# Three norms of a two-block transformer kernel: the low halves of x move from VectorE to GpSimd, and VectorE's order in the double norm is new

## The chip, the cores and the metric

The kernel runs on one core of a Trainium2 chip. The metric is device time in microseconds (us) of one execution of the whole program; a comparison goes by the median of several executions. The kernel before takes 3246.33 us (median of 3 runs, 3245.72 to 3248.89).

## The reference, cut to what matters

256 tokens of width 2048 in float32 go through two blocks, one after the other:

```python
# first block: two layers, each a mixer and an MLP
x = layer_norm(alpha * x + pool_mixer(x), g, b)            # "mix0"
x = layer_norm(alpha * x + mlp(x), g, b)                   # "mlp0"
x = layer_norm(alpha * x + dilated_attention(x), g, b)     # "mix1": the second mixing norm
x = layer_norm(alpha * x + mlp(x), g, b)                   # "mlp1"
# second block: one layer
hn = rmsnorm(x, attn_norm_w)                               # "attn2": directly behind mlp1, the double norm
h = x + concat(rmsnorm(ssm(hn)), rmsnorm(mla(hn))) @ w_out
h = h + conv_ffn(rmsnorm(h, ffn_norm_w))                   # "ffn2": the last norm in front of a product
return rmsnorm(h, final_norm_w)
```

Every product of an activation with a weight matrix is computed from two halves of each float32 operand: the high half is the value rounded to the matmul's input type (fp32r), the low half is value minus high half. A product is then the sum of three: high by high, high by low, low by high.

## The kernel before, in words

**Weights.** All weights are packed into chunks of 128x2048 float32 (1 MB), four chunks to a "quad". SyncE loads a chunk to `raw`, ScalarE copies it to `whi` (`hi1`, L599, 1.9 us), VectorE computes `wlo = raw - whi` (`lo1`, L1174, 2.3 us), TensorE uses both. Each of `raw`, `whi`, `wlo` has four slots, so a slot's next chunk waits for the last use of the one before it. Counting semaphores link them: `landed`, `hi_ready`, `lo_ready`, `chunk_used`.

**Norms.** Tokens lie on partitions in `resid` (two halves of 128 tokens, `tt` = 0 and 1, each 2048 wide). At a norm, VectorE adds the last partial sums out of PSUM (`add_half`, L1217), takes statistics (L1223, L1236), ScalarE takes the square root (`row_sqrt`, L640; `square_root`, L934), VectorE takes its reciprocal (L1247) and scales the rows in four blocks of 512 (`normalise`, L1258 in place, L1256 into `xn`). TensorE transposes each block (`turn_x`, L2195). ScalarE then makes a *piece* of 4x128 features by 128 tokens (`x_piece`): four scaled copies out of PSUM into `y_x` (L653 or L655) and the high half into `xhi` (L658), and increments `norm_hi`. The low half of the piece is `x_low` (L1261 to L1265), until now always on VectorE: it waits for `norm_hi`, computes `xlo = y_x - xhi` on 128x512 elements and increments `norm_lo`. A norm has eight pieces, (tt, p) = (0, 0) to (0, 3), then (1, 0) to (1, 3). `y_x` has room for four of them: piece (1, p) on ScalarE waits until x_low of (0, p) is done.

**Who reads the low halves.** TensorE goes on with `rows_first` (L2106 high by high, L2109 low weight, L2112 low half of x, L2122 low weight for tt = 0). For tt = 0 it takes L2106 and then L2112 for each piece p; L2112 waits for `norm_lo` of its piece. Behind piece (0, 2) it transposes the rows of tt = 1 (L2195). After (0, 3) come four groups of L2122, one per weight chunk, each waiting for `lo_ready` of its chunk; then tt = 1, three groups of four matmuls for each piece. SyncE's queue waits for the eighth `norm_lo` of attn2 before it loads the tables of the scan, and for that of ffn2 before the final gain and later weights.

**Order on VectorE.** It is written by hand. In `tail` (mix1, ffn2) the x_low calls stand between the last adds, the second `normalise` and the weight chunks: x_low (0, 3), then `lo1` of chunks 1 to 3, then x_low (1, 0) to (1, 3). The double norm is written out at L1655 to L1682: statistics of mlp1, `gain_rows_of` (L1646), `bias_rows_of` (L1652), then scaling for attn2.

**GpSimd** is idle at the three norms: it has finished the powers of the scan's factors (L465 to L468) and waits for `state_copied` of the scan, whose steps (L412 to L458) follow the double norm. Its last work is four squarings (L2037) ahead of ffn2. Each engine runs its instructions in the order of the program.

Of the kernel before, what the change touches and what calls it, by code (L numbers as in the profile page):

```python
# [13 lines left out]
F32 = mybir.dt.float32  # L14
F32R = mybir.dt.float32r
I32 = mybir.dt.int32
ALU = mybir.AluOpType
# [3 lines left out]
P = 128  # L21
# [6 lines left out]
SLOTS = 4  # L28
# [70 lines left out]
LO0, _l = {}, 0  # L99
for _name, _n in (("mix0", 8), ("mlp0", 8), ("mix1", 8), ("attn2", 8), ("q", 1), ("kv", 1), ("mla", 2), ("ffn2", 8)):  # L100
# [5 lines left out]
                                     ("mlp1", 1), ("attn2", 1), ("ffn2", 0), ("ffn2", 1), ("final", 0), ("final", 1)])}  # L106
VARIANCE = {c: i for i, c in enumerate(c for c in TOKEN if c[0] != "attn2")}
TURNED = {n: i for i, n in enumerate(("mix0", "mlp0", "mix1", "attn2", "ffn2"))}
GAIN = {"mix0": ("ln_mix_g", 0, "ln_mix_b", 0), "mlp0": ("ln_mlp_g", 0, "ln_mlp_b", 0), "mix1": ("ln_mix_g", DT, "ln_mix_b", DT),
        "attn2": ("attn_norm_w_2", 0, None, 0), "ffn2": ("ffn_norm_w_2", 0, None, 0)}  # L110
TURNED_IN = {n: ((0, 1, 2, 3), (4, 5, 6, 7)) for n in TURNED}
TURNED_IN["attn2"] = ((2, 3, 0, 1), (4, 5, 6, 7))
# [56 lines left out]
def build(nc, x_t, x_rows, gain_rows, weights, ssm_compact, ssm_skip, features, consts, dist_table, ssm_lam, positions, out):  # L169
    with ExitStack() as ctx:  # L170
        def sem(name):
            return ctx.enter_context(nc.semaphore(name))
# [41 lines left out]
        def at(name, kib, shape, dt=F32):  # L214
            return nc.alloc_sbuf_tensor_at(name, shape, dt, offset=arena + int(kib * 1024))
# [3 lines left out]
        xhi, xlo = x_pair[:, :, 0], x_pair[:, :, 1]  # L219
        x_in = at("x_in", 32, [P, DT, T])  # L220
        y_x = at("y_x", 48, [P, 4, 4, P])
# [103 lines left out]
        def ccol(name, a=0, n=None, rows=P):  # L325
# [24 lines left out]
        norm_sq, norm_var, norm_std, norm_y, norm_hi, norm_lo = (  # L350
            sem(n) for n in ("norm_sq", "norm_var", "norm_std", "norm_y", "norm_hi", "norm_lo"))
# [43 lines left out]
        def row_block(a, tt, nb):  # L395

            return a[:, tt, 512 * nb:512 * nb + 512]
# [194 lines left out]
        def _(act):  # L592
# [49 lines left out]
            def x_piece(name, y, tt, p):  # L642

                n = 4 * tt + p
                gain, g0, bias, b0 = GAIN[name]
                if LO0[name] + n >= 4:
                    act.wait_ge(norm_lo, LO0[name] + max(0, n - 3))
                act.wait_ge(tok_turned, 8 * TURNED[name] + n + 1)
                for i in range(4):
# [6 lines left out]
                ins.then_inc(x_scaled, 1)  # L656
                act.wait_ge(x_scaled, 8 * TURNED[name] + n + 1)
                act.activation(xhi[:, 4 * p:4 * p + 4, tt * P:tt * P + P], y[:, p], ACT.Copy).then_inc(norm_hi, 1)  # L658
# [509 lines left out]
        def _(dve):  # L1168
            step = Steps(dve, dve_steps)

            def lo1(q, s, width=CW):

                dve.wait_ge(hi_ready, q * SLOTS + (s + 1))
                dve.tensor_tensor(wlo[:, s, 0:width], raw[:, s, 0:width], whi[:, s, 0:width].bitcast(F32),  # L1174
                                  ALU.subtract).then_inc(lo_ready, 1)
# [74 lines left out]
            def normalise(name, tt):  # L1250

                open_rstd(name, tt)
                for nb in range(4):
                    x, r = row_block(resid, tt, nb), row_rstd[:, tt:tt + 1]
                    if GAIN[name][2] is None:
                        ins = dve.tensor_scalar(row_block(xn, tt, nb), x, r, None, ALU.mult)  # L1256
                    else:
                        ins = dve.tensor_scalar(x, x, row_mv[:, tt, 0:1], r, ALU.subtract, ALU.mult)  # L1258
                    ins.then_inc(tok_xc, 1)

            def x_low(name, y, tt, p):  # L1261

                dve.wait_ge(norm_hi, LO0[name] + 4 * tt + p + 1)
                o = slice(4 * p, 4 * p + 4), slice(tt * P, tt * P + P)
                dve.tensor_tensor(xlo[:, o[0], o[1]], y[:, p], xhi[:, o[0], o[1]].bitcast(F32), ALU.subtract).then_inc(norm_lo, 1)  # L1265

            def tail(name, last, sem_, base, y, q, widths=(CW,) * 4, none=False):


                rms, n = GAIN[name][2] is None, len(last)  # L1270

# [4 lines left out]
                for i, (nb, banks, _, done) in enumerate(last):  # L1276
                    dve.wait_ge(tail_done, done)
                    add_half(0, nb, banks[0], sem_, base + i + 1)
# [11 lines left out]
                else:  # L1290
                    lo1(q, 1, widths[1])
                x_low(name, y, 0, 0)
                if n == 4:
                    add_last(2)
                if not none:
                    x_low(name, y, 0, 1)
                add_last(n - 1)
                close_stats(1, rms)
                x_low(name, y, 0, 1 if none else 2)
                normalise(name, 1)  # L1300
                if none:
# [256 lines left out]
            q, u = QUAD["pool_out"], UNITS["pool_out"]  # L1558
# [73 lines left out]
            q, u = QUAD["attn_out"], UNITS["attn_out"]  # L1632
# [11 lines left out]
            def gain_rows_of(tt):  # L1644
                dve.wait_ge(tok_var, VARIANCE["mlp1", tt] + 1)
                step(dve.scalar_tensor_tensor(out=resid[:, tt, :], in0=resid[:, tt, :], scalar=row_mv[:, tt, 0:1], in1=row["mlp1_g"][:],  # L1646
                                              op0=ALU.subtract, op1=ALU.mult))
                step.settle()

            def bias_rows_of(tt):  # L1650
                open_rstd("mlp1", tt)
                dve.scalar_tensor_tensor(out=resid[:, tt, :], in0=resid[:, tt, :], scalar=row_rstd[:, tt:tt + 1], in1=row["mlp1_b"][:],  # L1652
                                         op0=ALU.mult, op1=ALU.add).then_inc(rows_biased, 1)
            q, base = QUAD["mixer"], UNITS["mlp1"] + 120
            last = mlp_tail("mlp1")  # L1655
            dve.wait_ge(rows_landed["mlp1"], 32)
            for i, (nb, banks, _, done) in enumerate(last):
                dve.wait_ge(tail_done, done)
                add_half(0, nb, banks[0], down_free, base + i + 1)
# [3 lines left out]
            for i, (nb, banks, place, _) in enumerate(last):  # L1663
                wait_used(dve, *place)
                add_half(1, nb, banks[1], down_free, base + 4 + i + 1)
                if i == 1:
                    dve.wait_ge(tok_std, TOKEN["attn2", 0] + 1)
                    dve.reciprocal(row_rstd[:, 0:1], row_std[:, 0:1]).then_inc(first_rstd, 1)
            close_stats(1, False)
            gain_rows_of(1)  # L1670
            x_low("attn2", y_x, 0, 0)
            bias_rows_of(1)
            x_low("attn2", y_x, 0, 1)
            lo1(q, 0)
            x_low("attn2", y_x, 0, 2)
            dve.wait_ge(rows_biased, 2)
            normalise("attn2", 1)
            x_low("attn2", y_x, 0, 3)
            for s in range(1, SLOTS):
                lo1(q, s)  # L1680
            for p in range(4):
                x_low("attn2", y_x, 1, p)  # L1682

            def lo_mixer(i0, i1):
                for c in MIXER[i0:i1]:
# [151 lines left out]
            for nb in range(2):  # L1837
                lo_mixer(39 + 2 * nb, 41 + 2 * nb)
                wait_used(dve, *PLACE["out_mla", 2 * nb + 1])
                n = FILL["out_mla", nb] + 1  # L1840
# [6 lines left out]
            q0, h0, n = QUAD["ffn"], HIDDEN["ffn"], FF2 // HID  # L1847
# [68 lines left out]
            q, base = q0 + 3 * n - 1, UNITS["ffn"] + 8 * (n - 1)  # L1916
# [15 lines left out]
        def _(pool):  # L1932
# [3 lines left out]
            for g in range(4):  # L1936
# [7 lines left out]
                n = 0  # L1944
                while shift < w:
# [4 lines left out]
                    src, shift, n = dst, shift * 2, n + 1  # L1950
# [70 lines left out]
                step.settle()  # L2021
            pool.sem_inc(powers_ready, 1)

            rest = 16 - SCAN_DVE
            for hf in range(2):
                first = 16 * hf + SCAN_DVE
# [7 lines left out]
            for i in range(4):  # L2034
                a = slice(2 * i, 2 * i + 2)
                pool.wait_ge(gated, i + 1)
                pool.tensor_tensor(ssm_tmp[:, a, :], y_mix[:, a, :], y_mix[:, a, :], ALU.mult).then_inc(ssm_sq, 1)  # L2037


        @block.tensor  # L2040
        def _(pe):
# [146 lines left out]
            def turn_x(name, src, tt):  # L2188


                for nb in range(4):
                    pe.wait_ge(tok_xc, 8 * TURNED[name] + 4 * tt + nb + 1)
                    for i in range(4):
# [620 lines left out]
```

## Time and profile before

| | |
|---|---|
| median of 3 runs | 3246.33 us |
| the profiled execution | 3246.32 us, its span 3244.5 us |
| TensorE (PE) busy in the span | 98% |
| VectorE (DVE) | 65% |
| ScalarE (ACT) | 45% |
| GpSimd (POOL) | 13% |
| DMA | 614 MB, 189 GB/s in the mean |

The profile is of one execution. A row of a timeline gives start and duration in us; where xN stands behind it, N instructions of the same kind are merged into one row. In brackets stands the idle time in front of an instruction and what ended it. The three norms of the change lie at about 1440 to 1476 us (mix1), 2142 to 2195 us (mlp1 and attn2) and 2484 to 2527 us (ffn2).

### The profile page before, as it was taken

How to read it: one execution, taken by the hardware profiler on the slowest of the kernel's cores; microseconds unless marked ns; L12 is line 12 of the kernel's file. 1: busy time of each engine (PE TensorE's matmuls, PEld its weight loads, DVE VectorE, ACT ScalarE, POOL GpSimd, SP SyncE). 2: the span in 40 equal slices, each digit the busy share in tenths (PEclk: the TensorE clock that was granted, in tenths of full speed). 3: DMA queues.
4: the chain of work that ended last, by engine and by line, in shares of the span. 5: the costliest groups of instructions: out<-in, count | busy, mean ns of one | idle time of the engine just before them, and what ended most of it. 6: DMA issues, size and time to landing. Idle time of an engine off the chain costs nothing.

```text
span 3244.5 us, 45151 instructions
## 1 busy us (share of the span) xinstructions
PE 3190.0 (98%) x17534; PEld 2795.1 (86%) x17534; DVE 2115.4 (65%) x1899; ACT 1472.6 (45%) x1364; POOL 405.6 (13%) x543
## 2 busy tenths in 40 slices
PE   8999999999999999999999999999899999999998
PEld 7988888888889999988888888879887888888887
DVE  7757665656576555657666666677757777676777
ACT  5455444444454333445444443454664544444443
POOL 2202433444352000000000000005100000000000
PEclk9999999999999999999999999999999999999999
DMA  7546555556645544447555555545334655555553
GB/s 272 187 179 234 203 202 210 196 202 206 207 165 199 191 164 174 172 156 272 187 189 193 191 186 191 194 158 196 130 142 151 225 189 194 186 192 190 187 192 117
DMA packets 120874, 614.22 MB, mean 189 GB/s; under 512 B 13520, under 2 KB 44368, under 8 KB 54480
## 3 DMA queue, kind: packets, MB, share of 16 engines
q1 hardware_dynamic: 97776, 595.77, 51.0%
q10 hardware_dynamic: 23008, 17.17, 1.7%
q8 instruction: 66, 1.08, 0.1%
q14 instruction: 24, 0.20, 0.0%
HBM read 600.31 MB, written 12.58 MB: 189 GB/s over the span
## 4 chain that ended last, share of the span: by engine, by line
PE 93%; ACT 2%; DVE 2%; issue 1%; DMA 1%; SPq 0%; DVEq 0%; ACTq 0%
PE ps L2068 28%; PE ps L2075 15%; PE ps L2183 11%; PE ps L2184 11%; PE ps L2185 11%; PE ps L2051 2%; PE ps L2052 2%; PE ps L2053 2%; PE ps L2341 1%; PE ps L2340 1%; PE ps L2339 1%; DVE wlo L1174 1%; ACT whi L599 1%; PE ps L2112 1%; PE ps L2106 1%
## 5 line engine op out<-in xcount | busy, mean ns | idle before, releaser
L599 ACT ACTIVATE whi<-raw 128x2048 fp32r<-128x2048 f32 (+1 forms) x564 | 1031.3, 1834 | 1487.0 <-PE ps L2075 840.2
L1174 DVE TENSOR_TENSOR wlo<-raw,whi 128x2048 fp32r<-128x2048 f32 (+2 forms) x568 | 1242.8, 2195 | 491.3 <-ACT whi L599 485.1
L2068 PE MATMUL ps<-x_pair,whi 128*128 128x512 f32 x4032 | 962.5, 391 | 0.9 <-PE ps L2112 0.9
L2068 PEld LDWEIGHTS ps<-x_pair,whi 128*128 128x128 f32 x4032 | 743.6, 188 | 147.7 <-issue 2.1
L2075 PEld LDWEIGHTS ps<-x_pair,wlo 128*128 128x128 f32 x4032 | 517.0, 191 | 19.6
L2075 PE MATMUL ps<-x_pair,wlo 128*128 128x256 f32 x4032 | 523.0, 283 | 0.0
L2183 PE MATMUL ps<-whi,hid_hi 128*128 128x512 f32 x1280 | 500.1, 391 | 0.1
L2184 PE MATMUL ps<-wlo,hid_hi 128*128 128x512 f32 x1280 | 498.6, 389 | 0.0
L2185 PE MATMUL ps<-whi,hid_lo 128*128 128x512 f32 x1280 | 498.2, 389 | 0.0
L1212 DVE TENSOR_TENSOR resid<-resid,ps 128x1024 f32<-128x1024 f32 x167 | 203.8, 1221 | 186.3 <-PE ps L2185 184.6
L2185 PEld LDWEIGHTS ps<-whi,hid_lo 128*128 128x128 f32 x1280 | 240.3, 188 | 50.4
L2183 PEld LDWEIGHTS ps<-whi,hid_hi 128*128 128x128 f32 x1280 | 240.5, 188 | 48.9 <-DVE resid L1212 0.5
L2184 PEld LDWEIGHTS ps<-wlo,hid_hi 128*128 128x128 f32 x1280 | 240.5, 188 | 47.8
L412 POOL TENSOR_TENSOR scan_room<-state,hop 128x64 f32<-128x64 f32 (+3 forms) x20 | 9.4, 471 | 1231.2 <-ACT state L985 1229.6
L1339 DVE TENSOR_REDUCE hid<-ps 128x256 f32<-128x512 f32 x120 | 83.0, 692 | 115.5 <-PE ps L2075 113.0
L2051 PE MATMUL ps<-x_pair,whi 128*128 128x256 f32 x432 | 124.6, 288 | 16.4 <-DVE wlo L1416 10.2
L2052 PE MATMUL ps<-x_pair,whi 128*128 128x256 f32 x432 | 123.7, 286 | 0.0
L2053 PE MATMUL ps<-x_pair,wlo 128*128 128x256 f32 x432 | 123.6, 286 | 0.0
L1598 DVE TENSOR_REDUCE qk_t<-ps 128x256 f32<-128x512 f32 x48 | 33.2, 691 | 127.2 <-PE ps L2075 127.2
L1339 DVE TENSOR_REDUCE up_sum<-ps 128x256 f32<-128x512 f32 x84 | 58.0, 691 | 67.4 <-PE ps L2075 65.9
L2051 PEld LDWEIGHTS ps<-x_pair,whi 128*128 128x128 f32 x432 | 84.6, 196 | 17.1 <-issue 17.1
L2052 PEld LDWEIGHTS ps<-x_pair,whi 128*128 128x128 f32 x432 | 84.6, 196 | 0.0
(381 smaller groups left out, 3495.8 us busy)
## 6 DMA issues: line engine op xcount, KB each, us to landing
raw<-weights SPq DMA_DIRECT2D x513, 1024.0 KB, 4.8
raw<-weights SPq DMA_DIRECT2D x40, 768.0 KB, 4.3
read_tab<-read_tables SPq DMA_DIRECT2D x2, 3072.0 KB, 10.6
drive_tables<-drive_out ACTq DMA_DIRECT2D x16, 256.0 KB, 2.2
read_tables<-c_wide ACTq DMA_DIRECT2D x32, 128.0 KB, 2.0
drive_tab<-drive_tables SPq DMA_DIRECT2D x4, 1024.0 KB, 8.0
x_in<-x_t SPq DMA_DIRECT2D x4, 512.0 KB, 10.2
resid<-x_rows ACTq DMA_DIRECT2D x1, 2048.0 KB, 8.0
```

The costliest lines, as they stand in the source:

```text
L599: act.activation(whi[:, s, 0:width], raw[:, s, 0:width], ACT.Copy).then_inc(hi_ready, 1)
L1174: dve.tensor_tensor(wlo[:, s, 0:width], raw[:, s, 0:width], whi[:, s, 0:width].bitcast(F32), ALU.subtract).then_inc(lo_ready, 1)
L1212: return dve.tensor_tensor(r, r, ps[:, bank:bank + 2, :], ALU.add).then_inc(sem_, n)
L1339: dve.tensor_reduce(out_[:, s, :], ps[:, bank, :].rearrange("p (h t) -> p t h", h=2), axis=AX.X, op=ALU.add).then_inc(tile_summed, 1)
L2051: pe.matmul(o, w_hi, x_hi, start=first, stop=False)
L2052: pe.matmul(o, w_hi, x_lo, start=False, stop=False)
L2053: return pe.matmul(o, w_lo, x_hi, start=False, stop=last)
L2068: ins = pe.matmul(o, whi[:, s, c], x_pair[:, k].rearrange("p h t -> p (h t)"), start=k == 0, stop=False)
L2075: ins = pe.matmul(o[:, 0:T], wlo[:, s, c], xhi[:, k, :], start=False, stop=k == DT - 1)
L2183: pe.matmul(o, xh[:, k, t], whi[:, s, c], start=first and j == 0, stop=False)
L2184: pe.matmul(o, xh[:, k, t], wlo[:, s, c], start=False, stop=False)
L2185: ins = pe.matmul(o, xl[:, k, t], whi[:, s, c], start=False, stop=last and j == 3)
```

## The change

The x_low of mix1, attn2 and ffn2, 24 instructions, leave VectorE for GpSimd, with the same waits and the same semaphores. In the double norm VectorE takes weight chunks 0 and 1 ahead of the second scaling and chunks 2 and 3 behind it.

```diff
+LOW_POOL = ("mix1", "attn2", "ffn2")
...
             def x_low(name, y, tt, p):
 
+                if name in LOW_POOL:
+                    return
                 dve.wait_ge(norm_hi, LO0[name] + 4 * tt + p + 1)
...
             close_stats(1, False)
             gain_rows_of(1)
-            x_low("attn2", y_x, 0, 0)
             bias_rows_of(1)
-            x_low("attn2", y_x, 0, 1)
             lo1(q, 0)
-            x_low("attn2", y_x, 0, 2)
+            lo1(q, 1)
             dve.wait_ge(rows_biased, 2)
             normalise("attn2", 1)
-            x_low("attn2", y_x, 0, 3)
-            for s in range(1, SLOTS):
-                lo1(q, s)
-            for p in range(4):
-                x_low("attn2", y_x, 1, p)
+            lo1(q, 2)
+            lo1(q, 3)
...
             pool.sem_inc(powers_ready, 1)
 
+            def x_lows(name):
+
+                for n in range(8):
+                    tt, p = n // 4, n % 4
+                    pool.wait_ge(norm_hi, LO0[name] + n + 1)
+                    o = slice(4 * p, 4 * p + 4), slice(tt * P, tt * P + P)
+                    pool.tensor_tensor(xlo[:, o[0], o[1]], y_x[:, p], xhi[:, o[0], o[1]].bitcast(F32), ALU.subtract).then_inc(norm_lo, 1)
+            x_lows("mix1")
+            x_lows("attn2")
+
             rest = 16 - SCAN_DVE
...
                 pool.tensor_tensor(ssm_tmp[:, a, :], y_mix[:, a, :], y_mix[:, a, :], ALU.mult).then_inc(ssm_sq, 1)
+            x_lows("ffn2")
```

## Rows read from the trace of the kernel before

**Rows 1.** The page, chain of work that ended last, by engine.
```profile
PE 93%; ACT 2%; DVE 2%; issue 1%; DMA 1%; SPq 0%; DVEq 0%; ACTq 0%
```

**Rows 2.** Waits of PE, 1440 to 1485: waiter <- releaser: us, times, longest.
```profile
PE ps L2122 <- DVE wlo L1174: 1.0, 1, 1.0
```

**Rows 3.** Waits of PE, 2150 to 2200.
```profile
PE ps L2112 <- DVE x_pair L1265: 2.2, 3, 0.9
PE ps L2122 <- DVE wlo L1174: 2.0, 2, 1.0
```

**Rows 4.** Waits of PE, 2495 to 2530.
```profile
PE ps L2112 <- DVE x_pair L1265: 1.5, 1, 1.5
```

**Rows 5.** Windows, 2181 to 2185: busy us of each engine, then PEclk, DMA share, GB/s.
```profile
2181.00:2185.00 4.00, 3.56 (x9) 2.77 (x10) 2.79 (x5) 0.60 (x1) 0.00 (x0) 0.58 1.02 416
```

**Rows 6.** Groups by line, DVE: x_low; busy us, mean ns, idle before.
```profile
L1265 DVE TENSOR_TENSOR x_pair<-y_x,x_pair 128x512 fp32r<-128x512 f32 x40 | 26.7, 689 | 13.0 <-ACT x_pair L658 12.9
```

**Rows 7.** Groups by line, POOL: the same shape.
```profile
L2037 POOL TENSOR_TENSOR ssm_tmp<-y_mix 128x512 f32<-128x512 f32 x4 | 4.2, 1041 | 103.2 <-DVE y_mix L1751 103.2
```

**Rows 8.** Timeline of POOL, four instructions that met DVE's.
```profile
45.29 2.01 POOL L1947 TENSOR_TENSOR win_a<-u_pad 128x1024 f32<-128x1024 f32 x1 [44.84 <-ACT u_pad L818]
...
71.39 1.96 POOL L1947 TENSOR_TENSOR win_b<-win_a 128x1024 f32<-128x1024 f32 x1
...
709.97 2.62 POOL L1982 TENSOR_TENSOR job_tmp<-compact,c_pow 128x160 f32<-128x160 f32 x1
...
964.56 7.21 POOL L465 TENSOR_TENSOR pow_re<-pow_re,hop 128x32 f32<-128x32 f32 x1
```

**Rows 9.** Timeline of DVE in the same four places.
```profile
41.07 8.39 DVE L1174 TENSOR_TENSOR wlo<-raw,whi 128x2048 fp32r<-128x2048 f32 x3
...
71.62 1.87 DVE L1392 TENSOR_SCALAR rope_wave<-rope_wave,const 128x256 f32<-128x256 f32 x1
...
712.17 1.50 DVE L1364 TENSOR_TENSOR hid_lo<-hid,hid_hi 128x1024 fp32r<-128x1024 f32 x1
...
965.33 5.09 DVE L1174 TENSOR_TENSOR wlo<-raw,whi 128x1536 fp32r<-128x1536 f32 x3
```

**Rows 10.** Timeline of DVE at mix1.
```profile
1454.77 1.92 DVE L1258 TENSOR_SCALAR resid<-resid,row_mv,row_rstd 128x512 f32<-128x512 f32 x4
...
1457.21 6.69 DVE L1174 TENSOR_TENSOR wlo<-raw,whi 128x2048 fp32r<-128x2048 f32 x3
```

**Rows 11.** Timeline of ACT at mix1: high half of piece (0, 3).
```profile
1455.55 0.63 ACT L658 ACTIVATE x_pair<-y_x 128x512 fp32r<-128x512 f32 x1
```

**Rows 12.** Timeline of DVE at the double norm.
```profile
2161.65 2.35 DVE L1646 SCALAR_TENSOR_TENSOR resid<-resid,row_mv,row_mlp_g 128x2048 f32<-128x2048 f32 x1
...
2170.87 1.68 DVE L1256 TENSOR_SCALAR xn<-resid,row_rstd 128x512 f32<-128x512 f32 x4
...
2174.70 6.69 DVE L1174 TENSOR_TENSOR wlo<-raw,whi 128x2048 fp32r<-128x2048 f32 x3
```

**Rows 13.** Timeline of PE at the double norm.
```profile
2171.69 1.91 PE L2195 MATMUL ps<-const,xn 128*128 128x128 f32 x16
...
2181.44 1.91 PE L2122 MATMUL ps<-wlo,x_pair 128*128 128x512 f32 x4 [1.00 <-DVE wlo L1174]
2183.15 1.91 PE L2106 MATMUL ps<-whi,x_pair 128*128 128x512 f32 x4
```

**Rows 14.** Timeline of ACT at the double norm: high half of piece (0, 3).
```profile
2173.43 0.63 ACT L658 ACTIVATE x_pair<-y_x 128x512 fp32r<-128x512 f32 x1
```

**Rows 15.** Timeline of DVE at ffn2.
```profile
2505.75 1.67 DVE L1256 TENSOR_SCALAR xn<-resid,row_rstd 128x512 f32<-128x512 f32 x4
...
2508.54 6.69 DVE L1174 TENSOR_TENSOR wlo<-raw,whi 128x2048 fp32r<-128x2048 f32 x3
```

**Rows 16.** Timeline of PE at ffn2.
```profile
2512.70 3.79 PE L2122 MATMUL ps<-wlo,x_pair 128*128 128x512 f32 x16
```

**Rows 17.** Timeline of ACT at ffn2: high half of piece (0, 3).
```profile
2506.58 0.63 ACT L658 ACTIVATE x_pair<-y_x 128x512 fp32r<-128x512 f32 x1
```

## The prediction, made before the changed kernel ran

> **What bounds the kernel now.** I read the chain of waits first. It shows TensorE on the path for 93% of the span [rows 1]; what the three norms cost beyond matmul time is what TensorE waits for inside them. So the waits of PE come next, one stretch for each norm. mix1: 1.0 us, once, for a low half of a weight chunk from VectorE [rows 2]. Double norm: 2.2 us for three low halves of x and 2.0 us for two of weights [rows 3]. ffn2: 1.5 us for one low half of x [rows 4]. Together 6.7 us, all of it released by VectorE: 0.21% of the time, and about the most that emptying VectorE's queue can give back. One more cost lies in the double norm: from 2181 to 2185 the granted clock of TensorE is 0.58, between its levels of 2.4 and 1.2 GHz [rows 5], and two groups of four matmuls take 1.91 us each [rows 13], where sixteen at full clock take 3.79 [rows 16]. They start 1.7 us apart instead of 0.9, which makes some 1.6 us in all. In front of it TensorE had stood still again and again.
>
> **What moves.** 24 x_low of 128x512 leave VectorE, 0.69 us each [rows 6]. One reads two tensors of SBUF on GpSimd, as the squaring of the same shape does, at 1.04 us [rows 7]. If the two engines ran independently, this would be a plain gain: VectorE loses 24 x 0.61 us (its pitch) of work, GpSimd was idle. So the question that decides is whether they do.
>
> The same moments on both engines answer it [rows 8, 9]. At 709.97 a GpSimd instruction on 160 elements starts with a VectorE `lo1` and takes 2.62 us; it ends as the VectorE instruction behind that `lo1` is under way, which takes 1.50 us where its kind takes 1.22. At 71.62 a VectorE scaling of 256 elements needs 1.87 us beside a GpSimd instruction that ends at 73.35. At 45.29 a GpSimd addition of 1024 elements runs its 2.01 us and three `lo1` take 8.39 us where three take 6.69 [rows 10]: 1.7 us more. So an instruction of one engine keeps one of the other out, in both directions, for `lo1` and for the scaling in `normalise`; additions out of PSUM and statistics I take as free. The 1024-element GpSimd instruction cost VectorE 1.7 us, so I put one of 512 at about 0.85 us of shared time, more than the 0.61 us that VectorE needed itself. Bounds: 0 (no meeting) and 1.04 us (whole duration).
>
> The Trainium skill, page "SBUF — State Buffer", section "SBUF: two separate sides", says this as a rule: VectorE with two SBUF inputs or in a two-port mode and GpSimd share a port pair under an exclusive lock, and whoever starts first holds it for the whole instruction. These rows agree; the rule speaks against the change. By "GPSIMD Engine Reference", section 3.1, GpSimd is 1.96 times slower here, an estimate of 1.35 us for an x_low; the trace's 1.04 us is used, and with 1.35 the sum below would be about 1 us higher.
>
> **mix1, step by step.** Pieces (0, 0) to (0, 2) are ready in time: GpSimd starts about 0.1 us behind `norm_hi` and ends (0, 2) at about 1455.05, ahead of TensorE's need at 1455.5. But `normalise` wants the port from 1454.4 and gets it only then: its first block ends at about 1455.35, the others follow at 0.46 us [rows 10]. Piece (0, 3) is ready at 1456.18 [rows 11], inside block three or four. If GpSimd takes its turn between blocks, the scaling ends at about 1457.4 (before: 1456.7). Then `lo1` of chunk 1 ends at 1459.6, chunk 2 at 1461.8 (already queued when piece (1, 0) is ready at 1460.1), GpSimd's (1, 0) takes 0.85, chunk 3 ends at 1464.8. Before, it ended at 1463.90 [rows 10]. TensorE waits for it last: **+0.9 us**, where the empty queue promised -1.0. Bounds: -1.0, and +1.8 if one more x_low gets in.
>
> **Double norm.** `gain_rows_of` ends at 2164.0 [rows 12]; (0, 0) waits for that, ends at 2164.85 (before 2164.7), `bias_rows_of` ends at 2167.05, (0, 1) at 2167.9, chunk 0 at 2170.05, (0, 2) at 2170.9, chunk 1 at 2173.05. TensorE gets its three pieces 0.1 to 0.3 us later than before. Now the new order: the second scaling comes behind chunk 1, at 2173.3 instead of 2170.87 [rows 12], and (0, 3), ready at 2174.06 [rows 14], pushes in; it ends at 2175.65. The transposes of tt = 1, before from 2171.69 [rows 13], end at about 2176.3, 2.7 us later. But two chunks are done already. Chunk 2 ends at 2177.8, (1, 0) at 2178.65, chunk 3 at 2180.8, where it ended at 2181.39 [rows 12]. TensorE: (0, 3) from 2176.2, two times 0.95, three groups of L2122 by 0.91 make 2180.8: both arrive together. The last group starts at about 2180.85 instead of 2181.44 [rows 13]: **-0.6 us**. The low clock I leave as it was, since its cause, pauses of TensorE, stays; bounds -2.2 (it goes) and +1.5 (another one).
>
> **ffn2.** (0, 2) no longer waits behind the scaling: GpSimd has it at 2506.46, TensorE at 2506.5 instead of 2508.1; that is the 1.5 us of [rows 4]. It is given back: the scaling starts 0.7 later than 2505.75 [rows 15], (0, 3), ready at 2507.21 [rows 17], takes its turn, the scaling ends at 2508.6 (before 2507.4). Chunks 1 and 2 end at 2510.8 and 2512.95, (1, 0) takes 0.85, chunk 3 ends at 2515.95; before, 2515.23 [rows 15]. The last group of L2122 started at 2512.70 + 3 x 0.9 = 2515.4 [rows 16], now 2516.0: **+0.6 us**. Whether chunk 2 or (1, 0) is first there is decided by 0.1 us; the other way it is +2.2. Lower bound -1.5.
>
> **What hides the rest.** For tt = 1 TensorE needs a piece every 2.7 us and starts on low halves behind eight matmuls; GpSimd needs 1.04. ScalarE's pieces wait for x_low four pieces back, done in time. Queued behind the eighth `norm_lo` on SyncE: the scan's tables (same moment as before) and, at ffn2, later weights, 1.2 us later and needed some 15 us after. GpSimd's scan starts at 2221, 35 us behind its x_low. I price these at 0; a missed cover would cost about the 1 us by which they are late.
>
> **Sum.** +0.9 - 0.6 + 0.6 = +0.9 us on the profiled execution's 3246.32 (0.01 under the median): **3247.2 us**.
>
> **Rivals.**
> A: *the port hardly matters*; GpSimd slips between. All of rows 2 to 4 is won, -1.0 - 4.2 - 1.5 = -6.7: 3239.6. For it: the waits are real. Against: rows 8 and 9. Half of it, or only the low clock gone (-1.6), is likelier than the whole: 3243 to 3245.6.
> B: *GpSimd is shut out for a whole run of `lo1`* (slower). At 964.56 a GpSimd instruction of 32 elements, asked for in the last block of a scaling, took 7.21 us, over three `lo1` in a row and their neighbours [rows 8, 9]. x_low (0, 3) is asked for at just that place in mix1 and ffn2. It decides if the request falls into the last block: by my times at mix1 1456.26 against a block that starts at about 1456.2, at ffn2 2507.29 against 2507.43. TensorE then waits for (0, 3) with all chunks done behind. mix1: chunks end at 1463.3, (0, 3) at 1464.2, then 0.95 + 3.63 to tt = 1 at 1468.9 instead of 1465.0, +3.9. ffn2: (0, 3) at 2515.4, tt = 1 at 2520.0 instead of 2516.3, +3.7. At mix1 alone the sum is +3.9, 3250.2; at both +7.0, 3253.3. Against it: at 45.29 a ready `lo1` did let GpSimd in, so this is no rule between equal instructions.
> By the skill's lock page, the port changes hands at an instruction's end; B is what the 964.56 row shows beyond it.
>
> **Chances.** Forecast 0.52 (its own range 3245 to 3249.5); A in whole or part 0.18, with -6.5 us or more 0.05 of it; B at one place 0.18; B at both, or with a further pause at the double norm, 0.12. Range 3242 to 3252.5: it cuts off the whole of A and B at both places. 0.2%, about what can be told from no change here, is 6.5 us. Faster by more: 0.05; within: 0.82; slower by more: 0.13.
>
> **What would show it.** GpSimd: x_low of about 1.04 us where VectorE idles and 2 to 3 us where it meets a `lo1`; above 6 us would be B. VectorE: the second `normalise` stretched from 1.92 and 1.67 to some 2.8 us, three `lo1` from 6.69 to about 7.5. PE: the wait for x_pair at ffn2 gone, those for wlo still there. Wrong would be: scalings and `lo1` as long as before beside running x_low (A), or a wait of PE for x_pair of 3 us or more at piece (0, 3) (B).

## The result and the profile after

The kernel before ran 3245.82 us (median of 14 runs, 3244.04 to 3248.89), the changed one 3253.12 us (14 runs, 3250.58 to 3256.58): ratio 1.0021, 95% interval 1.0013 to 1.0028. It is slower by 7.3 us: clear of noise, and just over the 0.2% named as the bound, which lies inside the interval. Forecast were 3247.2 us and a range up to 3252.5; the result lies 0.6 us above that range. The changed kernel's profiled execution has a span of 3251.3 us.

Line numbers have moved: `x_low` on GpSimd is L2028, `lo1` L1175, the scalings L1259 and L1257, the additions of the double norm L1649 and L1655; TensorE's matmuls of high by high are L2115, of the low half of x L2121, of the low half of W for tt = 0 L2131, the transposes L2204.

The chain of waits of the changed kernel, by engine, against [rows 1]: one per cent has gone from TensorE to VectorE.
```profile
PE 92%; DVE 3%; ACT 2%; DMA 1%; issue 1%; SPq 0%; POOL 0%; ACTq 0%; DVEq 0%; POOLq 0%
```
Its waits of PE in the three norms, in the order of [rows 2], [rows 3] and [rows 4] (waiter <- releaser: us in total, times, longest):
```profile
PE ps L2131 <- DVE wlo L1175: 2.1, 1, 2.1
...
PE ps L2204 <- DVE xn L1257: 2.3, 2, 1.6
PE ps L2121 <- POOL x_pair L2028: 1.9, 2, 1.0
PE ps L2115 <- ACT x_pair L659: 1.0, 1, 1.0
...
PE ps L2131 <- DVE wlo L1175: 3.2, 2, 2.1
PE ps L2115 <- ACT x_pair L659: 0.9, 1, 0.9
PE ps L2121 <- POOL x_pair L2028: 0.2, 1, 0.2
```
Read them against the rows of before: the 1.0 us for wlo at mix1 has become 2.1; at the double norm the wait for wlo is gone, and one for xn stands in its place, from the order in which a run of `lo1` now comes ahead of the scaling; at ffn2 the 1.5 us for x are 0.2, and 3.2 us for wlo are new. VectorE was relieved of 24 instructions, and its weight chunks come later.

Why they do is on VectorE's timeline in the three norms (start us, us, instruction), which answers to rows 10, 12 and 15:
```profile
1456.13 3.58 DVE L1259 TENSOR_SCALAR resid<-resid,row_mv,row_rstd 128x512 f32<-128x512 f32 x4
1459.63 7.77 DVE L1175 TENSOR_TENSOR wlo<-raw,whi 128x2048 fp32r<-128x2048 f32 x3
...
2167.73 3.05 DVE L1655 SCALAR_TENSOR_TENSOR resid<-resid,row_rstd,row_mlp_b 128x2048 f32<-128x2048 f32 x1
2170.70 6.66 DVE L1175 TENSOR_TENSOR wlo<-raw,whi 128x2048 fp32r<-128x2048 f32 x2
2177.46 2.69 DVE L1257 TENSOR_SCALAR xn<-resid,row_rstd 128x512 f32<-128x512 f32 x4
2180.07 5.57 DVE L1175 TENSOR_TENSOR wlo<-raw,whi 128x2048 fp32r<-128x2048 f32 x2
...
2508.09 3.50 DVE L1257 TENSOR_SCALAR xn<-resid,row_rstd 128x512 f32<-128x512 f32 x4
2511.51 8.88 DVE L1175 TENSOR_TENSOR wlo<-raw,whi 128x2048 fp32r<-128x2048 f32 x3
```
Three `lo1` that took 6.69 us take 7.77 and 8.88: one GpSimd turn (one x_low let in between two VectorE instructions) and two, 1.08 to 1.10 us each. The scalings take 3.58 and 3.50 where they took 1.92 and 1.67: two turns each. GpSimd's own timeline at mix1 and at ffn2, and its whole group on the page (busy us, mean ns, idle before), stand for [rows 7]:
```profile
1455.79 1.30 POOL L2028 TENSOR_TENSOR x_pair<-y_x,x_pair 128x512 fp32r<-128x512 f32 x1 [2.56 <-ACT x_pair L659]
1458.03 1.40 POOL L2028 TENSOR_TENSOR x_pair<-y_x,x_pair 128x512 fp32r<-128x512 f32 x1 [0.94 <-ACT x_pair L659]
1461.89 9.17 POOL L2028 TENSOR_TENSOR x_pair<-y_x,x_pair 128x512 fp32r<-128x512 f32 x4 [2.46 <-ACT x_pair L659]
...
2513.12 9.64 POOL L2028 TENSOR_TENSOR x_pair<-y_x,x_pair 128x512 fp32r<-128x512 f32 x4 [2.21 <-ACT x_pair L659]
...
L2028 POOL TENSOR_TENSOR x_pair<-y_x,x_pair 128x512 fp32r<-128x512 f32 x24 | 48.4, 2034 | 1277.1 <-ACT x_pair L659 1277.1
```
Where nothing meets it an `x_low` takes 1.30 us, not 1.04, and the mean with the meetings is 2.03. The last four of a norm spread over more than 9 us.

One more cost is at ffn2. Its windows, and TensorE's timeline (columns as in [rows 5] and [rows 16]):
```profile
2520.00:2524.00 4.00, 3.56 (x9) 2.77 (x10) 0.39 (x1) 0.60 (x1) 2.76 (x2) 0.58 0.92 352
```
```profile
2517.15 1.21 PE L2131 MATMUL ps<-wlo,x_pair 128*128 128x512 f32 x4 [1.15 <-DVE wlo L1175]
2520.44 1.92 PE L2131 MATMUL ps<-wlo,x_pair 128*128 128x512 f32 x4 [2.08 <-DVE wlo L1175]
2522.16 1.91 PE L2115 MATMUL ps<-whi,x_pair 128*128 128x512 f32 x4
```
Behind the two waits the granted clock is 0.58 over 4 us, and two groups of four take 1.9 us where they took about 1.1. Before, the four groups ran on without a pause in 3.79 us [rows 16]. By the same reckoning as at [rows 5] that is 1.6 us more.

The double norm has its low clock too, but earlier than before: not behind the last wait for wlo, but in the transposes of tt = 1, behind the wait for xn. TensorE's timeline there, and the window:
```profile
2178.09 0.63 PE L2204 MATMUL ps<-const,xn 128*128 128x128 f32 x4 [1.64 <-DVE xn L1257]
2179.42 2.82 PE L2204 MATMUL ps<-const,xn 128*128 128x128 f32 x12 [0.69 <-DVE xn L1257]
```
```profile
2178.00:2182.00 4.00, 3.21 (x17) 3.01 (x17) 4.00 (x4) 3.12 (x10) 2.37 (x2) 0.67 0.80 289
```
Twelve transposes take 2.82 us where sixteen took 1.91 [rows 13]. A first stretch of low clock lies at 2168 to 2172 (0.64), between TensorE's waits for pieces of x.

### The profile page after: what moved, and what is told of

Same layout as the page of the kernel before. It is cut to its first block, busy times and chain, and to the rows that moved or that the text cites. A ratio compares the mean times of both kernels' runs of the same rounds, so it can differ in the third digit from the quotient of the medians.

```text
span 3251.3 us, 45151 instructions
## 1 busy us (share of the span) xinstructions
PE 3192.7 (98%) x17534; PEld 2797.0 (86%) x17534; DVE 2114.8 (65%) x1875; ACT 1472.7 (45%) x1364; POOL 455.2 (14%) x567
## 3 DMA queue, kind: packets, MB, share of 16 engines
q8 instruction: 66, 1.08, 0.1%
## 4 chain that ended last, share of the span: by engine, by line
PE 92%; DVE 3%; ACT 2%; DMA 1%; issue 1%; SPq 0%; POOL 0%; ACTq 0%; DVEq 0%; POOLq 0%
PE ps L2077 28%; PE ps L2084 15%; PE ps L2192 11%; PE ps L2193 11%; PE ps L2194 11%; PE ps L2060 2%; PE ps L2061 2%; PE ps L2062 2%; DVE wlo L1175 1%; PE ps L2348 1%; PE ps L2349 1%; PE ps L2350 1%; DMA raw<-weights 1%; ACT whi L600 1%; PE ps L2115 1%
## 5 line engine op out<-in xcount | busy, mean ns | idle before, releaser
L1175 DVE TENSOR_TENSOR wlo<-raw,whi 128x2048 fp32r<-128x2048 f32 (+2 forms) x568 | 1252.8, 2212 | 500.0 <-ACT whi L600 494.0
L2028 POOL TENSOR_TENSOR x_pair<-y_x,x_pair 128x512 fp32r<-128x512 f32 x24 | 48.4, 2034 | 1277.1 <-ACT x_pair L659 1277.1
```

## The experiments

All ratios are against the kernel before, measured on the same chip beside the run (its medians there: 3245.87 us for e1 to e4, 3245.97 for e5, e6 and e8, 3246.14 for e9 to e11). e7 measures durations alone: it is one execution (3249.75 us), and its time is not compared.

| label | what is different | us | ratio, 95% interval | above before |
|---|---|---|---|---|
| e1_mix1_only | GpSimd takes mix1's x_low only | 3247.76 | 1.0004, 0.9995 to 1.0013 | +1.9 |
| e2_attn2_only | the double norm's only, new order | 3248.08 | 1.0009, 1.0000 to 1.0018 | +2.2 |
| e3_ffn2_only | ffn2's only | 3249.90 | 1.0014, 1.0004 to 1.0023 | +4.0 |
| e4_memset | all 24 are memsets | 3239.55 | 0.9980, 0.9971 to 0.9989 | -6.3 |
| e5_attn2_old_order | as e2, VectorE's order of before | 3249.74 | 1.0011, 1.0001 to 1.0020 | +3.8 |
| e6_order_only | no x_low moved, new orders | 3239.05 | 0.9977, 0.9967 to 0.9987 | -6.9 |
| e8_tile0_only | GpSimd takes tt = 0 only | 3247.59 | 1.0006, 0.9997 to 1.0015 | +1.6 |
| e9_order_ffn2 | e6 at ffn2 only | 3244.25 | 0.9993, 0.9984 to 1.0002 | -1.9 |
| e10_order_attn2 | e6 at the double norm only | 3243.23 | 0.9992, 0.9983 to 1.0001 | -2.9 |
| e11_order_mix1 | e6 at mix1 only | 3243.32 | 0.9992, 0.9983 to 1.0001 | -2.8 |

The last column is a difference of medians. The intervals of e1, e2, e8, e9, e10 and e11 reach to 1, so their differences of 1.6 to 2.9 us are near what the executions can tell. Executions of one kernel differ by several us, and in the 13 profiles a good part of that arises away from the three norms: the first product of mix1 starts anywhere from 1449.85 to 1452.81 us, though no run changes anything ahead of that norm.

Inside the norms the profiles repeat far better. The next table gives, for each norm, the us on TensorE's timeline from the start of its first product (high by high, piece (0, 0)) to the start of the high-by-high product of piece (1, 2), which is late enough to hold the waits and the low clock behind them:

| kernel | mix1 | double norm | ffn2 |
|---|---|---|---|
| norm as before, in the profiles of before and of every run that leaves it alone | 19.42 to 19.47 (7 profiles) | 24.88 to 24.91 (4), 26.49 and 26.50 (2) | 21.07 to 21.16 (6), 22.66 (1) |
| the changed kernel | 21.20 | 26.77 | 25.49 |
| e1, e2, e3: that norm alone | 21.16 | 26.26 | 25.55 |
| e4_memset | 18.41 | 22.10 | 19.87 |
| e5_attn2_old_order | | 29.96 | |
| e8_tile0_only | 20.08 | 27.25 | 21.73 |
| e6_order_only | 18.09 | 23.26 | 19.46 |
| e11, e10, e9: that norm's order alone | 18.13 | 23.26 | 19.43 |

The two values of the old double norm are the same code with and without a stretch of low clock: before and e9 have it, e1, e3, e7 and e11 don't, though TensorE makes the same two waits of 1.0 us in front. From e1, against the 1.91 us at 2181.44 in [rows 13]:
```profile
2184.87 1.19 PE L2134 MATMUL ps<-wlo,x_pair 128*128 128x512 f32 x4 [0.99 <-DVE wlo L1175]
```
So 1.6 us at the double norm come and go without any edit, and the 22.66 us at ffn2 (e7) are the same thing in a norm that e7 leaves alone (granted clock 0.83 from 2512 to 2516). By this table the change costs +1.7 us at mix1, +1.9 at the double norm (+0.3 against an execution with the low clock) and +4.4 at ffn2: 8.0 or 6.4 us, around the 7.3 measured.

### Which norm loses: e1, e2, e3

```diff
-LOW_POOL = ("mix1", "attn2", "ffn2")
+LOW_POOL = ("mix1", )        # e1; ("attn2", ) in e2; ("ffn2", ) in e3
```
with the calls of `x_lows` for the other norms left out, and in e1 and e3 the order of before at the double norm.

> Only the eight x_low of mix1 are on GpSimd; double norm and ffn2 are as before. Port theory (a GpSimd x_low and VectorE's lo1 or scaling shut each other out, so VectorE gets to its last weight chunk later): the three lo1 of mix1 take about 7.8 us instead of 6.69, the second scaling 3.6 instead of 1.92, TensorE's wait for wlo is about 2 us instead of 1.0; the time is 1 to 2 us over before. Rival, the new order in the double norm costs it: no change here (0). Rival, the whole program shifts for another reason (placement, run to run): no change here, or as much in each of the three single kernels.

> Only the double norm is changed: its x_low on GpSimd and chunks 0 and 1 ahead of the second scaling. Port theory: by the profile of the changed kernel this norm pays only about 0.4 us, since the two chunks done early give back what the waits cost: 0 to +1 us over before. Rival, the new order in the double norm costs the time: most of the 7 us is here.

> Only the eight x_low of ffn2 are on GpSimd. Port theory: the three lo1 take about 8.9 us instead of 6.69 since two x_low of the second token half get in between, TensorE's wait for the last chunk is 2 to 3 us, and behind it the granted clock falls once, which costs some 1.6 us more: +3.5 to +5 us over before, more than half of the whole loss. Rival, GpSimd's own latency (TensorE waits for x_low itself): the waits of PE are for x_pair, not for wlo. Order rival: 0.

The three add up to +8.1 us, the whole change is +7.3: the loss is the sum of its places, and half of it or more is at ffn2. e1 and e3 came out as expected. e2 did not: 0 to +1 us was expected and +2.2 came, with an interval from 1.0000; its profile was taken on one of its fastest executions (3245.62 us). VectorE's rows repeat those of the changed kernel to 0.1 us. From e3, VectorE at ffn2 and the waits of PE there:
```profile
2503.57 3.51 DVE L1257 TENSOR_SCALAR xn<-resid,row_rstd 128x512 f32<-128x512 f32 x4
2507.00 8.88 DVE L1175 TENSOR_TENSOR wlo<-raw,whi 128x2048 fp32r<-128x2048 f32 x3
```
```profile
PE ps L2134 <- DVE wlo L1175: 3.3, 2, 2.1
```

### Is it the port, or the moved work itself: e4

The low halves of x are not computed here: each `x_low` on GpSimd is a memset of the same tile to zero. Order, semaphores and shapes stay.
```diff
-    pool.tensor_tensor(xlo[...], y_x[:, p], xhi[...].bitcast(F32), ALU.subtract).then_inc(norm_lo, 1)
+    pool.memset(xlo[...].bitcast(F32), 0.0).then_inc(norm_lo, 1)
```


> The changed kernel, but each of the 24 x_low on GpSimd is a memset of the same 128x512 piece of xlo to zero: the low half of x is left out of the products behind the three norms. Same waits, same semaphores, same order; but GpSimd reads nothing from SBUF. Port theory: the three lo1 of each norm take 6.7 us again, TensorE's waits for wlo go, and the time is below before by up to 6.7 us (rows 2 to 4 of waits), some 9 to 13 us below the changed kernel. If the write side of the port is what is shared, the scalings stay stretched by some 0.5 us each and the gain is smaller, 2 to 4 us below before. Rival, the waits and the order themselves cost it (semaphores through GpSimd): the time stays above before.

It ran 3239.55 us, 6.3 below before and 13.6 below the changed kernel (13.1 by the table: 2.8 at mix1, 4.7 at the double norm, 5.6 at ffn2), and lands on the 3239.6 that rival A gave for a port that doesn't matter. That the two numbers meet is in part luck: at the double norm TensorE still waits 1.2 us for xn and 2.8 us for high halves from ScalarE, where those were 0 and 1.5, and its low clock of before is gone. From its profile, VectorE at mix1 and GpSimd's group of x_low (ns min/median/max):
```profile
1453.78 1.92 DVE L1259 TENSOR_SCALAR resid<-resid,row_mv,row_rstd 128x512 f32<-128x512 f32 x4
1455.61 6.69 DVE L1175 TENSOR_TENSOR wlo<-raw,whi 128x2048 fp32r<-128x2048 f32 x3
```
```profile
L2028 POOL MEMSET x_pair<- x24: 524/525/622, 1447.5 to 2508.8; 128x512 f32 x24
```
A memset starts and ends inside a running `lo1` (at 1455.66, 0.53 us) and neither is longer for it; scaling and `lo1` are back at the 1.92 and 6.69 us of [rows 10]. So GpSimd's work as such, its semaphores and VectorE's shorter queue don't cost; what costs is that the subtraction reads its tensors. A memset is also shorter than the subtraction, so part of the 13.6 us can be low halves that come sooner; that doesn't touch the length of `lo1`. A GpSimd instruction that reads one tensor beside a `lo1` was not tried. The Trainium skill, page "SBUF — State Buffer", section "SBUF: two separate sides", restricts the lock in just this way: an op of VectorE with two SBUF inputs is kept out only by a GpSimd op that reads SBUF. This run agrees, with 6.69 us.

### Why 1.30 us and not 1.04: e7

The kernel before, with 60 more GpSimd instructions on 128x256 inside the first feed-forward part:
```diff
+for _ in range(12):
+    pool.tensor_tensor(c_, a, a, ALU.subtract)                        # L2030
+    pool.tensor_tensor(c_, a, b_, ALU.subtract)                       # L2032
+    pool.tensor_tensor(c_.bitcast(F32R), a, b_, ALU.subtract)         # L2034
+    pool.tensor_tensor(v[:, :, 64:128], c4, v[:, :, 0:64], ALU.subtract)  # L2036, strips
+    pool.memset(c_, 0.0)                                              # L2038
```


> The kernel before with 60 more instructions on GpSimd inside the first feed-forward part, where GpSimd is idle, twelve each of five forms on 128x256 f32: a tensor minus itself, a tensor minus another, the same with fp32r output, the same with first input and output taken as four strips of 64 columns, and a memset. The forecast took the 1.04 us of the squaring (a tensor times itself, 128x512) for x_low, which takes 1.28 to 1.30 us. Theory 'a second input tensor costs': the second form is some 25 per cent longer than the first and the others are as the second. Rival 'the rounding to fp32r costs': only the third is longer. Rival 'the strips cost': only the fourth. If none differs, what is left is the operation or the neighbours on VectorE. The minimum of each form is what counts.

Its groups (ns min/median/max, first and last start):
```profile
L2030 POOL TENSOR_TENSOR scan_room<-scan_room x12: 612/613/617, 1529.8 to 1591.0; 128x256 f32<-128x256 f32 x12
L2032 POOL TENSOR_TENSOR scan_room<-scan_room x12: 733/740/2780, 1530.5 to 1591.7; 128x256 f32<-128x256 f32 x12
L2034 POOL TENSOR_TENSOR scan_room<-scan_room x12: 737/2666/2771, 1531.3 to 1594.6; 128x256 fp32r<-128x256 f32 x12
L2036 POOL TENSOR_TENSOR scan_room<-scan_room x12: 731/741/1607, 1534.0 to 1595.4; 128x256 f32<-128x256 f32 x12
L2038 POOL MEMSET scan_room<- x12: 311/312/315, 1534.8 to 1596.2; 128x256 f32 x12
```
The minimum counts, since the maxima are meetings with VectorE. A second input tensor (two different ones in place of one read twice) makes 612 into 733 ns, a factor of 1.20; fp32r and strips add nothing. The squaring that the prediction took as its measure [rows 7] reads one tensor twice: 1.04 x 1.20 is 1.25, near the 1.28 to 1.30 of x_low. The two-tensor forms that were asked for during a `lo1` took 2.7 to 2.8 us. The even 612 and 311 ns of the other two forms say nothing on the port: in GpSimd's and VectorE's timelines no memset, and of the form with one tensor only the last 0.1 us of two, fell beside a `lo1`.

### The four pieces of the second token tile: e8

```diff
-                if name in LOW_POOL:
+                if name in LOW_POOL and tt == 0:
                     return
+                if name in LOW_POOL and p == 0:
+                    dve.wait_ge(norm_lo, LO0[name] + 4)
...
-                for n in range(8):     # GpSimd
+                for n in range(4):
```
and in the double norm the four x_low of tt = 1 are again behind VectorE's last `lo1`.

> As the changed kernel, but GpSimd takes only the four pieces of token tile 0 in each norm; the four of token tile 1 are back on VectorE behind its runs of lo1. Theory 'the loss is the four pieces of token tile 1 pushing in between runs of lo1, and the scaling that one or two pieces of token tile 0 stretch': three runs of lo1 at the last norm come down from 8.88 to at most 7.8 us each and at the second mixing norm from 7.77 to 6.7 to 7.1, the waits for wlo shrink, and half or more of the 7.3 us come back: 3248 to 3250. Rival 'the loss is already made by the pieces of token tile 0 (the scaling of 3.5 us)': the time stays within 1.5 us of 3253.

It is 1.6 us above before instead of 7.3: at 3247.59 us 0.4 better than the first theory's range of 3248 to 3250. VectorE at mix1, then at ffn2:
```profile
1454.12 3.57 DVE L1259 TENSOR_SCALAR resid<-resid,row_mv,row_rstd 128x512 f32<-128x512 f32 x4
1457.62 6.68 DVE L1175 TENSOR_TENSOR wlo<-raw,whi 128x2048 fp32r<-128x2048 f32 x3
...
2508.03 3.51 DVE L1257 TENSOR_SCALAR xn<-resid,row_rstd 128x512 f32<-128x512 f32 x4
2511.46 6.68 DVE L1175 TENSOR_TENSOR wlo<-raw,whi 128x2048 fp32r<-128x2048 f32 x3
```
The scaling is stretched as in the changed kernel, by the pieces of tt = 0; the three `lo1` are whole again. At mix1 and at ffn2 one wait for wlo of 1.0 us is left. So most of the loss comes from pieces (1, p), which TensorE needs several us later and which push in ahead of the chunks that it needs at once: 5.7 us by the medians; by the table 1.1 at mix1 and 3.8 at ffn2, and nothing at the double norm, which is 0.5 us longer here than in the changed kernel.

### The order of VectorE: e5, e6, e9, e10, e11

e5 is e2 with VectorE's order of before: chunk 0, scaling, chunks 1 to 3.

> Only the double norm's eight low halves of x are on GpSimd, and VectorE keeps the order of before there: run 0 of lo1, the second scaling, then runs 1 to 3. The double norm alone with the new order cost 2.2 us. Theory 'the new order is worth about a run': with the old order the matmuls of token tile 0 reach chunk 1 of W before its low half is there, as they did before (two waits of 2.0 us at that point), so the wait for wlo comes back and the time is 0 to 2 us above that of the new order, 3248 to 3250 us. Rival 'the new order is what costs': it put a run of lo1 ahead of the scaling, so the turning waits 2.3 us for xn; with the old order that wait goes and the time is back at before, within 1 us.

It is 3.8 us above before, e2 2.2: the intervals overlap, and the new order is not what costs. (The table's 3.7 us between them come from e5's slowest execution and one of e2's fastest.) What it shows is another thing. Both engines at the double norm, and what PE waited for:
```profile
2175.90 6.77 POOL L2027 TENSOR_TENSOR x_pair<-y_x,x_pair 128x512 fp32r<-128x512 f32 x1 [2.43 <-ACT x_pair L659]
```
```profile
2174.86 6.68 DVE L1175 TENSOR_TENSOR wlo<-raw,whi 128x2048 fp32r<-128x2048 f32 x3
```
```profile
PE ps L2118 <- POOL x_pair L2027: 8.6, 4, 5.3
```
Piece (0, 3) is asked for 1.0 us into the first of three `lo1`, and gets the port only when the third has ended; none of the three is stretched. That is the mechanism of rival B, at a place for which it wasn't given. In the changed kernel GpSimd asked in the same way at 2513.12, 1.6 us into a `lo1`, and was let in behind it. The wait for wlo that the first theory wanted back did not come: it is hidden behind the 5.3 us for x. So e5's time lies in that theory's range (3248 to 3250) by another mechanism, and whether the 6.77 us come in each of its executions isn't known.

e6 leaves every x_low on VectorE and changes the order alone:
```diff
                 elif n == 2:
                     add_last(0)
+                    if not none:
+                        lo1(q, 1, widths[1])             # mix1
...
-                normalise(name, 1)
                 if none:
+                    lo1(q, 1, widths[1])                 # ffn2
                     x_low(name, y, 0, 2)
+                normalise(name, 1)
                 x_low(name, y, 0, 3)
-                for s in range(2 if n == 1 else 1, SLOTS):
+                for s in range(1 if n == 4 else 2, SLOTS):
...
             normalise("attn2", 1)
+            lo1(q, 1)                                    # double norm
             x_low("attn2", y_x, 0, 3)
-            for s in range(1, SLOTS):
+            for s in range(2, SLOTS):
```


> Nothing is on GpSimd; only VectorE's order is new, in all three places: run 1 of lo1 right behind the last add in the second mixing norm, between the second scaling and the last x_low of token tile 0 in the double norm, and ahead of the second scaling in the last norm. Theory 'the waits for wlo can be had by order alone': the waits of before for wlo (1.0 us at the second mixing norm, two of 2.0 us at the double norm, 1.5 us for x at the last norm) shrink, and the time is 3 to 5 us below before. Rival 'VectorE is full there': whatever is brought forward pushes x_low or the scaling back by as much, TensorE waits as long for another thing, and the time is within 1 us of before.

It ran 3239.05 us, 6.9 below before and 14 below the changed kernel: the lowest median of all (e4's interval overlaps it), 2 us better than expected, with nothing left out. Its waits of PE for VectorE and ScalarE at the double norm, then at ffn2 (at mix1 there is none), and the granted clock over the stretch where [rows 5] had 0.58:
```profile
PE ps L2116 <- DVE x_pair L1265: 2.2, 3, 1.0
PE ps L2110 <- ACT x_pair L658: 1.5, 2, 1.0
PE ps L2126 <- DVE wlo L1174: 0.5, 1, 0.5
...
PE ps L2110 <- ACT x_pair L658: 0.7, 1, 0.7
```
```profile
2175.00:2185.00 10.00, 9.52 (x42) 7.56 (x41) 6.37 (x7) 6.70 (x15) 0.00 (x0) 1.00 0.99 369
```
The last three take the places apart:

> The kernel before with VectorE's order changed at the last norm alone: run 1 of lo1 and x_low (0,2) ahead of the second scaling. The new order in all three norms gave 6.9 us. Theory 'the gain is the waits removed, shared out by place': before, TensorE waited 1.5 us there for x and came 0.7 us late for want of the next x, and a stretch of low clock can follow; so 1.5 to 2.5 us of the gain are here. Rival 'most of the gain is here, as most of the changed kernel's loss was': 4 us or more.

> The kernel before with VectorE's order changed at the double norm alone: run 1 of lo1 between the second scaling and x_low (0,3). By the waits removed (two for wlo of 2.0 us in all, 0.5 left) 1.5 us, and with the 3.4 us stretch of low clock that stood behind it in the kernel before up to 3.5 us. Rival 'the piece (0,3) that is now 2.2 us later costs what the run gains': 0.5 us or less.

> The kernel before with VectorE's order changed at the second mixing norm alone: run 1 of lo1 right behind the last add of the first tile. The wait for wlo of 1.0 us goes: 1.0 us faster. Rival 'the pieces of x that are 2.2 us later cost it again': no change.

-1.9, -2.9 and -2.8 us, together -7.6 against -6.9. In their profiles the wait for wlo at mix1 is gone (e11), that at the double norm is 0.5 instead of 2.0 (e10), and the wait for x at ffn2 is gone (e9). ffn2 and the double norm came out inside what was expected, and e9 refutes the rival that put 4 us or more at ffn2. mix1 gave 2.8 where 1.0 us of wait was to be had; the interval (0.9983 to 1.0001) doesn't settle that, but the table does: 1.3 us, the rest is scatter. By the table the double norm gives 1.6 us, or 3.2 against an execution with the low clock, and ffn2 1.6: 4.6 or 6.2 us for e6. e10's profile has no low clock behind the double norm, but neither have four of the six profiles with the old order there, so that the new order removes it is not shown.

## Why the prediction was wrong

**What bounds the kernel**: the size held, the account only in part. The waits of [rows 2 to 4] are 6.7 us; e4 gets 6.3 and e6 6.9. But in e6 2.7 us of these waits still stand (2.2 for x and 0.5 for wlo at the double norm). It removes 4.0 us of them; by the table it gains 4.6 us, or 6.2 against an execution with the low clock, and what is beyond that is scatter.

**That the port decides** held, and is shown by e4 against the changed kernel: 13.6 us between a GpSimd instruction that reads two tensors and one that reads none, with three `lo1` of 6.69 us against 7.77 and 8.88.

**The size of one turn** failed. Put at 0.85 us (bounds 0 to 1.04), one turn costs a `lo1` 1.08 to 1.10 us, and x_low alone takes 1.30 where the bound above was 1.04. The bound came from an instruction that reads one tensor twice [rows 7]; e7 shows the factor of 1.20. The estimate of 1.35 us, made from the Trainium skill's page "GPSIMD Engine Reference", section 3.1, was nearer, and the prediction had set it aside.

**mix1, +0.9**: e1 measured +1.9, the table has +1.7. The turns came in the number forecast, two in the scaling and one between the runs of `lo1`; each was longer. Counted from the norm's first product, the scaling ended 1.24 us later (forecast 0.7), a queue without x_low (0, 3) gave back 0.6, and the run grew by 1.08 (forecast 0.85). The wait grew from 1.0 to 2.1 us. Here only the size was off.

**Double norm, -0.6**: e2 measured +2.2, the table has +1.9, or +0.3 against an execution with the low clock. The three turns of the first pieces were priced at 0.85; they stretched L1655 by 0.70 and chunks 0 and 1 by 1.08 each, and the transposes waited 2.3 us for xn. Then the low clock, left as it was in the forecast, fell on the transposes. Counted from the norm's first product they ended 5.2 us later than before, where 2.7 was forecast, and TensorE reached the last group of L2131 some 2.0 us later instead of 0.6 earlier. Chunk 3 had by then been done for 1.3 us: the forecast had both arrive together. What the port costs there is read from e4, which has the same order and is 4.7 us shorter in this norm than the changed kernel.

**ffn2, +0.6**: the step that failed most; e3 measured +4.0, the table has +4.4. The prediction let one piece, (1, 0), between chunks 2 and 3, at 0.85 us, and kept +2.2 for the other order, (1, 0) between chunks 1 and 2. Two got in: (1, 0) behind chunk 1 and (1, 1) behind chunk 2, for 8.88 us in place of 6.69 [rows 15]. The two turns in the scaling, which were forecast, stretched it by 1.83 us in place of 1.2. So the last group of L2131 started 2.7 us later, counted from the norm's first product, and waited 2.08 us. Behind it came a stretch of low clock, 1.6 us, which the range of this term did not hold at all: it was held possible only for the double norm. Both profiles with this ffn2 have it (the changed kernel's and e3's), of the seven with the old one only e7's has any.

**Rival A** is out for the change, and is near to what e4 shows once the port is free. **Rival B**'s 3253.3 us is what was measured, but by another way: the longest x_low in the changed kernel is 3.37 us, and no wait for x of 3 us is there. What came was ordinary turns, more of them and longer. B's mechanism is real (e5: 6.77 us), though. That the measured time lies only 0.6 us beyond the range is no merit of the terms: it was drawn for half of A and B at one place, and neither happened.

What stays open is what lets GpSimd in at one end of a `lo1` and keeps it out at the next, and what decides in which executions the clock falls.

## What to carry to other kernels

Work moved from a loaded VectorE to an idle GpSimd was free here only in the form that read nothing from SBUF (e4's memset); a subtraction of two tensors came back as turns between the VectorE instructions that stayed, each longer (1.09 us) than the instruction that left (0.61), and at times that no one chose. Count the pieces that become ready while the critical engine's run is going on, not only those that TensorE waits for: the ones needed later cost most here (e8: 4.9 of the 6.1 us at mix1 and ffn2). And before moving work off a full engine, look whether its order is at fault: here the order alone gave 6.9 us (4.6 to 6.2 by the norms' own timelines), as much as making the moved work free of the port. And where single places are worth 1 to 3 us and executions scatter by several, measure from a fixed instruction in front of the place to one behind it.

## What the hardware showed beyond what was expected

- On GpSimd a subtraction with a second input tensor takes 1.20 times as long as one of a tensor with itself (733 and 612 ns on 128x256); rounding to fp32r on the way out and strips of 64 columns add at most 4 ns (737 and 731).
- A GpSimd memset takes 0.52 to 0.53 us on 128x512, inside a running `lo1` too, and doesn't stretch it. One of the 24, which started in the last block of a scaling at ffn2, took 0.62.
- GpSimd, once waiting, is mostly let in at the end of VectorE's current instruction (1.08 to 1.10 us per `lo1`), but not surely: 6.77 us over three `lo1` in e5.
- Two pauses of TensorE of 1.15 and 2.08 us at ffn2 were followed by a stretch at a granted clock of 0.58, with groups of 1.9 instead of 1.1 us. But the same code with the same pauses (two of 1.0 us, old double norm) has the stretch in two profiles and not in four, a difference of 1.6 us. What makes the clock fall was not tested.
